# Projection units dealt anew over the attention steps of the first block

## What was changed

A table gives the number of units for each step of the first block in place of a product; the order of the units stays. Before, the counts were 3 6 3 2 4 2 (A), 4 4 4 4 (M), 4 4 4 4 (C), 2 4 2 2 (B), and then nothing was left for the last two B steps. Now they are the same in A, then 4 4 6 6 (M), 4 3 3 2 (C), 2 2 1 1 2 1 (B), and 1 in the step behind. The positions at which the output's parts are split move with it.

```diff
 def units_in_step(block, pairs, t):
 
-    spans = len(pairs[t][0]["subs"]) if t < len(pairs) else 1
-    return spans * (3 if block == 1 and t < len(STEPS["A"]) else 2)
+    if block == 1:
+        return B1_UNITS[t] if t < len(B1_UNITS) else 2
+    return 2 * len(pairs[t][0]["subs"]) if t < len(pairs) else 2
...
+B1_UNITS = (3, 6, 3, 2, 4, 2) + (4, 4, 6, 6) + (4, 3, 3, 2) + (2, 2, 1, 1, 2, 1, 1)
...
-                    yield from until(66)
+                    yield from until(62)
                     for n in range(7):
                         split_out(l, n)
...
                     for n in range(7):
-                        yield from until(66 + 2 * ((n + 1) // 2))
+                        yield from until(61 + 2 * min(2, (n + 1) // 2))
                         out_lo(l, n)
```

## The program it belongs to

```python
proj = x @ w_in                      # aq ak av ag, bcq bckv bkr bg, cq ck cv cg, mq mg
ya = _banded_chunk_attention(aq, ak, av, A_PREV_CHUNKS, rel_bias=rel_bias)
yb = _mla(bcq, bckv, bkr, positions, mla_q_norm, w_uq, mla_kv_norm, w_ukv)
yc = _banded_chunk_attention(rope(cq), rope(ck), cv, SWA_PREV_CHUNKS, sinks=swa_sinks)
ym = _memory_attention(mq, mem, w_mem_kv)
gated = concatenate([ya * silu(ag), yb * silu(bg), yc * silu(cg), ym * silu(mg)])
h = layer_norm(alpha * x + gated @ w_out)
```

## Where the time went without the edit

| what | value |
|---|---|
| median of three runs | 1688.37 us (1687.51 to 1689.11) |
| the profiled execution's own time | 1686.72 us |
| its span | 1684.9 us |
| TensorE (PE) busy | 1628.2 us, 97% |
| VectorE (DVE) busy | 780.1 us, 46% |
| ScalarE (ACT) busy | 696.6 us, 41% |
| GpSimd (POOL) busy | 678.4 us, 40% |
| mean granted TensorE clock | 0.99 |

### One profiled run, no edit

One profiled execution on the slowest core, in us unless ns is written; L12 is line 12 of the kernel. 1 busy time (PEld: TensorE's weight loads), 2 busy tenths in 40 slices (PEclk: granted clock), 3 DMA queues, 4 the chain that ended last, 5 costly groups with the idle time before them and its releaser, 6 DMA issues.

```text
span 1684.9 us, 23556 instructions
## 1 busy us (share of the span) xinstructions
PE 1628.2 (97%) x8770; PEld 1314.3 (78%) x8770; DVE 780.1 (46%) x1428; ACT 696.6 (41%) x1152; POOL 678.4 (40%) x514
## 2 busy tenths in 40 slices
PE   7999899999999999999999999999999999999999
PEld 6876678787667778778888888887877888888887
DVE  7425564402656367663554034524665455304540
ACT  4445552534545254653443133432554443213431
POOL 3533206442421433535443444345344444444433
PEclk9999999999999989999999999999999999999999
DMA  7222113222210322212222322234121222222222
GB/s 276 102 76 71 58 34 143 78 99 76 72 59 24 113 75 83 76 51 101 76 98 91 109 100 91 72 112 126 58 76 53 99 100 93 77 104 100 100 90 85
DMA packets 26879, 150.69 MB, mean 89 GB/s; under 512 B 3888, under 2 KB 4144, under 8 KB 12912
## 3 DMA queue, kind: packets, MB, share of 16 engines
q1 hardware_dynamic: 23968, 142.78, 24.9%
q10 hardware_dynamic: 2832, 6.84, 1.1%
HBM read 142.66 MB, written 2.10 MB: 86 GB/s over the span
## 4 chain that ended last, share of the span: by engine, by line
PE 67%; issue 19%; POOL 9%; DVE 3%; DMA 1%; ACT 1%; POOLq 0%; ACTq 0%; DVEq 0%
PE ring L607 59%; POOL w_lo L587 9%; PE outs L679 2%; PE scores L659 1%; PE ring L659 1%; PE ring L688 1%; PE ring L702 1%; DMA xt<-in_x 1%; PE scores L688 1%; DVE mix_l L1862 0%; DVE probs_t L1639 0%; PE ring L736 0%; DVE xt L1814 0%; ACT w_hi L1144 0%; DVE g L1857 0%
## 5 line engine op out<-in xcount | busy, mean ns | idle before, releaser
L587 POOL TENSOR_TENSOR w_lo<-w_stage,w_hi 128x258 fp32r<-128x258 f32 (+6 forms) x478 | 656.0, 1402 | 986.1 <-ACT w_hi L1144 584.2
L607 PE MATMUL ring<-xh,w_lo 128*128 128x512 f32 x1296 | 516.9, 399 | 27.6 <-DVE w_lo L1569 11.0
L607 PE MATMUL ring<-xl,w_hi 128*128 128x512 f32 x1296 | 510.1, 394 | 0.0
L607 PE MATMUL ring<-xh,w_hi 128*128 128x512 f32 x1296 | 509.3, 393 | 0.0
L607 PEld LDWEIGHTS ring<-xh,w_lo 128*128 128x128 f32 x1296 | 245.1, 189 | 89.0 <-issue 18.8
L607 PEld LDWEIGHTS ring<-xh,w_hi 128*128 128x128 f32 x1296 | 244.9, 189 | 54.9
L607 PEld LDWEIGHTS ring<-xl,w_hi 128*128 128x128 f32 x1296 | 245.3, 189 | 49.7
L1500 ACT ACTIVATE w_hi<-w_stage 128x2048 fp32r<-128x2048 f32 (+2 forms) x70 | 116.6, 1666 | 154.9 <-PE ring L607 154.9
L1510 ACT ACTIVATE g<-ring,convw 128x512 f32<-128x512 f32 x88 | 68.1, 778 | 241.5 <-DVE ring L2017 241.5
L1144 ACT ACTIVATE w_hi<-w_stage 128x2064 fp32r<-128x2064 f32 (+2 forms) x85 | 127.7, 1514 | 79.2 <-PE ring L607 68.8
L1999 DVE TENSOR_TENSOR xt<-xt,ring 128x512 f32<-128x512 f32 x48 | 33.0, 688 | 233.3 <-PE ring L607 233.3
(11 more groups left out here) (287 smaller groups left out, 2156.0 us busy)
## 6 DMA issues: line engine op xcount, KB each, us to landing
w_stage<-in_mixed SPq DMA_DIRECT2D x62, 1032.0 KB, 4.8
w_stage<-in_up SPq DMA_DIRECT2D x44, 1024.0 KB, 4.8
w_stage<-in_down SPq DMA_DIRECT2D x16, 768.0 KB, 4.3
w_stage<-in_down SPq DMA_DIRECT2D x16, 640.0 KB, 3.9
xt<-in_x ACTq DMA_DIRECT2D x4, 512.0 KB, 11.6
g<-q SPq DMA_DIRECT2D x16, 128.0 KB, 2.3
out_t<-xt ACTq DMA_DIRECT2D x8, 256.0 KB, 2.0
mem_f<-in_mem SPq DMA_DIRECT2D x1, 1024.0 KB, 9.8
```

Of the source, the lines that this page charges most:

```text
L587: ins = nc.gpsimd.tensor_tensor(w_lo[:, slot, cols], source[:, cols], w_hi[:, slot, cols].bitcast(F32), ALU.subtract)
L607: ins = nc.tensor.matmul(o, lhs, rhs, start=start, stop=stop, skip_group_check=True)
```

## On the chip

The edit hardly moved the run time (+0.42%).

The kernel became slower: 1696.44 us in the median against 1687.92 us, ratio 1.0042 with a 95% interval of 1.0022 to 1.0062. The same two kernels in a second series gave 1695.34 us against 1689.25 us, 1.0033 (1.0012 to 1.0053). The forecast was 1691 us, with a range of 1685 to 1696 us: 1688.37 us times 1.0042 is 1695.5 us, at the upper end of it, and the first series' own median lies 0.4 us above it.

What follows compares the result with a forecast made beforehand. The prediction took TensorE to bound these steps, with only its waits able to change. Added and removed waits summed to +1.4 us a layer, about 2.8 us (0.17%) over two layers, giving 1691 us, range 1685 to 1696.

Steps and rivals of the forecast that it cites:

- largest chance, 0.45: Whole kernel: time within 0.2% of the kernel before, 0.45; faster by over 0.2% had 0.16, slower by over 0.2% 0.39.
- Filling the last steps: Last B steps, where no units were left: units put there take away nearly all 1.3 us of TensorE's waits per layer.
- `bg1` was to lose 1.8 us: Start of bg1: its bank passes from bg0's to that of C's last inverse sums, emptied late; 1.8 us added per layer.
- The output projection was to wait 1.5 us: End of layer: high-part copies stand behind bg1's result, so low parts trail the output projection; 1.5 us of waits added.
- `cg1` behind `cg0`: Bank turns: cg1 now follows cg0 directly and waits for ScalarE's copy, about 0.8 us added per layer.
- `cg0` behind `uq3`: Bank turns: cg0 no longer follows uq3 in its bank, which removes 0.8 us per layer.
- The wait of `bg0`: bg0 still follows cg1; its 3.0 us wait may shrink by about 1.2 as VectorE's rotary work moves one step earlier.
- The six-unit step: M step with six units: value tiles come right behind the key tiles, an added 0.6 us per layer.
- the premise that only waits can change: TensorE throughout these steps: it bounds them and no work is removed, so only its waits can change.
- the sum of 1.4 us a layer: All terms per layer: 0.8 + 0.6 + 1.8 + 1.5 added, 1.3 + 0.8 + 1.2 removed, or +1.4 us.

## Afterwards

### Why the forecast had the right side but too little

The main cause of the slower time: dealing the units anew puts new or longer waits on TensorE's path in each layer (1.54 us for the bank of `bg1`, 0.9 us more for GpSimd's weight split, 0.73 us at the output projection, 0.73 us at the key and value tiles), and they outweigh what the units in the last steps win. TensorE's idle time rose from 56.7 us to 60.7 us in one profile of the change and 59.7 us in another; in the profiles of the two halves of the change, run apart, it rose by 2.2 us (the last steps) and 1.9 us (the steps of M and C). The change measured 1.0033 to 1.0042 times the kernel before, where the forecast of 1691 us stood for 1.0017. Its largest chance, 0.45, was on a time within 0.2% of the kernel before; what came, slower by more than that, had 0.39.

Point by point, per layer (`cg`, `bg`, `uq` are tiles of projections):

- Filling the last steps was to win nearly all of 1.3 us. It won 1.0 us: the waits for VectorE's copies of the transposed probabilities fell from 1.3 to 0.3 us.
- `bg1` was to lose 1.8 us because its accumulator passes to the bank of inverse sums that VectorE empties late. It waited 1.54 us. Giving `bg1` the other bank removed that wait, and the kernel took 1692.33 us, 1.0012 times the kernel before; 0.78 us a layer came back, where the last inverse sums then waited for `bg1`.
- The output projection was to wait 1.5 us, because the high-part copies stand behind `bg1`'s result. It waited 0.73 us (0.56 and 0.17); behind the second of these, TensorE's timeline has no wait for the low parts. Here the term was twice too large.
- `cg1` behind `cg0` was to wait 0.8 us and waited 0.69 us; the 0.8 us of `cg0` behind `uq3` went, as forecast.
- The wait of `bg0`, 3.0 us, was to shrink by 1.2 us because the rotary work on the queries `qb` would hold VectorE one step earlier. It shrank by 0.64 us, to 2.36 us. That work held VectorE until 198.8 us, so that the exponentials in front of ScalarE's copy of `cg1` began at 199.92 us; from there to `bg0`'s start ScalarE had no gap. Its second operation took 1.24 us in place of 0.68 us, as it now ran beside a GpSimd split (6.11 us in place of 5.66 us), which is as much as the shortfall. It is so in both layers and in every kernel with the new counts of M and C, but no run moved this work alone. The operation, first before and then after:

```profile
194.01 0.68 DVE L1613 TENSOR_TENSOR qb<-qb,cos 32x512 f32<-32x512 f32 x1
```

```profile
191.07 1.24 DVE L1617 TENSOR_TENSOR qb<-qb,cos 32x512 f32<-32x512 f32 x1
```

- The six-unit step was to add 0.6 us between key and value tiles; it added 0.73 us (0.42 us for a key tile's copy, 0.31 us for a value tile's).
- Missed: more units in M also bring the rotary work on `cq1` one step forward, where it meets GpSimd's split of the next weights. The split took 6.86 us instead of 5.95 us, and TensorE's wait for it rose from 0.4 to 1.3 us. With that work held back by two units and all else as in the change, the split took 5.95 us, the wait 0.4 us, and the kernel 1693.14 us against 1695.34 us for the whole change beside it; at the same clock of 0.988 the means are 1692.3 and 1694.9 us. This 0.9 us is nearly all that the steps of M and C lose.

So the forecast read the turns of the banks rightly, and two steps failed. The list of terms counted banks and ScalarE, and left out VectorE's work against GpSimd's, 0.9 us a layer. And the premise that only waits can change did not hold: TensorE was also busy about 0.8 us longer a layer at the same clock. With the measured terms the sum of 1.4 us a layer becomes 2.15 us; the idle time of the attention of the two layers rose by 1.86 and 2.15 us. That the sum came so near is in part luck: `bg1`, the output projection and `cg1` were put 1.1 us too high, the other terms 1.9 us too low.

Both operands of the rotary operations lie in SBUF. The Trainium skill, page "SBUF — State Buffer", section "Who interferes with whom", says that a VectorE instruction with two SBUF inputs contends with a GpSimd instruction that reads SBUF. The trace agrees: the three operations on `cq1` took 3.19 us in place of 2.05 us beside the split, and the split 0.91 us longer.

The lower clock in the first profile of the change (0.986 against 0.990) is not its doing. In a second series the mean granted clock was 0.9874 with the change and 0.9871 without. At the same clock of 0.988 the two kernels were 6.0 us apart in that series: 3.0 to 4.0 us is idle time, most of the rest the longer busy time, whose cause no run shows.

### What to carry to other kernels

When work is dealt anew over steps, write down for every accumulator which result held its bank before, and when that one is emptied; filling a gap of 1.0 us by work that then waits 1.5 us for its bank is a loss. List everything that counts in the moved unit, on all engines, and look what each piece lands beside. Change order and bank plan together: with the banks laid out for the new order (`bg0` and `bg1` on one bank, the inverse sums on the other) the same counts took 1685.41 us against 1690.73 us for the kernel before, ratio 0.9977 (0.9960 to 0.9994). Look at the clock before crediting the waits: this gain came with a mean granted clock of 0.9900 against 0.9867, and at equal clock (0.991) the kernel was not faster than the one before.

### What the runs showed of the hardware

TensorE's granted clock fell to its lower level (1.2 GHz, granted 0.50, in place of 2.4 GHz) for some microseconds after a wait or thin work, in some executions of one and the same program. Over 31 executions of the kernel before its mean was 0.981 to 0.991, and the times 1683.86 to 1697.59 us, 0.8%: more than the change is worth. The windows of the kernel after show it behind `bg0`'s wait of 2.36 us (stretch, its length, busy time and count of PE, PEld, DVE, ACT and POOL, granted clock, DMA share, GB/s):

```profile
200.00:205.00 5.00, 2.64 (x12) 1.72 (x10) 2.16 (x7) 4.77 (x14) 0.00 (x0) 1.00 0.00 0
205.00:210.00 5.00, 5.00 (x33) 3.75 (x33) 2.69 (x12) 4.02 (x11) 0.00 (x0) 0.66 0.02 3
```

In the profile of the kernel before, the same place, behind a wait of 3.0 us, kept 1.00. Nor does a busy engine keep the clock: in the second layer of the change it fell behind 24 matmuls of one column each (the means of squares), while the windows count TensorE busy throughout.

```profile
420.00:425.00 5.00, 5.00 (x32) 4.65 (x31) 0.06 (x1) 0.60 (x1) 0.00 (x0) 0.86 0.00 0
425.00:430.00 5.00, 5.00 (x26) 3.27 (x24) 1.08 (x5) 4.77 (x6) 0.89 (x2) 0.50 0.26 66
```

In the second profile of the same kernel the clock was 1.00 all through these two stretches.

One profile of each of two kernels can therefore differ by several microseconds of clock that neither caused; the waits, which repeat in both layers and in every profile, are the better evidence.
